# A decoder step's last quarter of gathered expert rows, summed in four column groups and folded at the end

## The edit

The last quarter now uses the four column groups as the prompt quarters do: head pair j sums into rows 32j to 32j+31 of the accumulator. After the last quad ScalarE and VectorE each copy one half of the 128x1024 accumulator to `head_parts` in SBUF, TensorE multiplies it with the 128x32 fold matrix (row r goes to token r mod 32) in two matmuls into two other banks, and VectorE adds those to the residual. The final norm is unchanged.

```diff
--- before.py
+++ after.py
@@ -328,6 +328,7 @@
         keysT = at(94.5, [2, P])
         keys = at(95.5, [2, P])
         fold = ident[:, 1, 0:NS]
+        head_parts = hn_a[:, 0]
         zw = at(119, [2, QW, NS])
         ring = [at(127 + 4 * i, [D]) for i in range(9)] + [at(187 + 4 * i, [D]) for i in range(RING - 9)]
         h_dot = bank[:, 2:4].rearrange("p a b -> p (a b)")
@@ -401,6 +402,7 @@
             sem, ("tk_gap", "tk_exp", "id_next", "idvf", "idv_done", "gelu_done", "w_done", "wv_done", "z_done",
                   "u_free", "v_free", "acc_free"))
         f_sqrt, f_out = sem("f_sqrt"), sem("f_out")
+        parts_out, parts_sum = sem("parts_out"), sem("parts_sum")
         h_in = sem("h_in")
         st_y = sem("st_y")
         stored, st_lat, st_pool = sem("stored"), sem("st_lat"), sem("st_pool")
@@ -1147,12 +1149,9 @@
                 first, final = (n % 4 == 0, n % 4 == 3) if n < QUARTERS - 1 else (True, True)
                 for c in range(2):
                     for j in range(4):
-                        prompt = n < QUARTERS - 1
-                        rows_out = slice(32 * j, 32 * j + 32) if prompt else slice(0, NS)
-                        last = pe.matmul(bank[rows_out, c], zw[:, n % 2, QW // 4 * j + m],
+                        last = pe.matmul(bank[32 * j:32 * j + 32, c], zw[:, n % 2, QW // 4 * j + m],
                                          ring[at_slot[j] % RING][:, c * 512:(c + 1) * 512],
-                                         start=(first and m == 0 and (prompt or j == 0)),
-                                         stop=(final and m == QW // 4 - 1 and (prompt or j == 3)))
+                                         start=(first and m == 0), stop=(final and m == QW // 4 - 1))
                 last.then_inc(v_free, 1)
 
             for unit in part(0):
@@ -1166,6 +1165,10 @@
                 for m in range(QW // 4):
                     bg.advance(PLACE["v", n, 4 * m + 3] - 1 - LAG)
                     weigh(n, m)
+            pe.wait_ge(parts_out, 2)
+            for c in range(2):
+                last = pe.matmul(bank[0:NS, 4 + c], fold, head_parts[:, c * 512:(c + 1) * 512], start=True, stop=True)
+            last.then_inc(parts_sum, 1)
 
 
         @block.scalar
@@ -1498,8 +1501,10 @@
                 if n < QUARTERS - 1:
                     bg.advance(PLACE["u", n, 18 if n == 0 else 16] - LAG)
                     picked_exp(n + 1)
-            for p in (TILES - 2, TILES - 1):
-                final_mean(p)
+            final_mean(TILES - 2)
+            act.wait_ge(v_free, v_quads(QUARTERS - 1, QW - 1))
+            copy(head_parts[:, 0:512], bank[:, 0]).then_inc(parts_out, 1)
+            final_mean(TILES - 1)
 
 
 
@@ -1960,9 +1965,14 @@
                         next(pieces, None)
             weights(QUARTERS - 1)
             spread(QUARTERS - 1)
-            for p in (TILES - 2, TILES - 1):
-                add_sum(p)
-                final_out(p)
+            add_sum(TILES - 2)
+            final_out(TILES - 2)
+            dve.wait_ge(v_free, v_quads(QUARTERS - 1, QW - 1))
+            dve.tensor_copy(head_parts[:, 512:D], bank[:, 1]).then_inc(parts_out, 1)
+            dve.wait_ge(parts_sum, 1)
+            y = hall[TILES - 1][0:NS]
+            tt(y, y, bank[0:NS, 4:6].rearrange("p a b -> p (a b)"), ALU.add).then_inc(acc_free, 1)
+            final_out(TILES - 1)
 
 
 # ---- launch: one core; inputs and outputs as the reference has them ----
```

## The program it belongs to

```python
def chunk(args):                       # 128 tokens, 128 picked experts each
    hc, ic, gc = args
    a = jax.nn.gelu(jnp.einsum('cd,ckd->ck', hc, peer_u[ic]), approximate=False)
    return jnp.einsum('ck,ckd->cd', gc * a, peer_v[ic])
...
y = h + peer_ffn(rmsnorm(h, lp['ffn_norm']), lp)
...
y_prompt = rmsnorm(yp, final_norm)
y_sample = rmsnorm(ys, final_norm)
```

## Baseline

| what | value |
|---|---|
| median of 3 timed runs | 2231.72 us (2226.97 to 2232.36) |
| the profiled execution, first to last instruction (span) | 2349.2 us |
| TensorE matmul busy | 1398.2 us, 60% of the span |
| VectorE busy | 1197.2 us, 51% |
| GpSimd busy | 1107.1 us, 47% |
| DMA, mean rate over the span | 293 GB/s |
| mean granted TensorE clock over the span | 0.766 of full |

### Its profile

The page is one execution under the profiler, slowest core; times in us unless marked ns, Lnnn a source line. Parts: engine busy times, 40 slices in busy tenths (PEclk is TensorE's granted clock), DMA queues, the critical chain, the costliest instruction groups (busy, mean ns, idle before and its releaser), DMA issues.

```text
span 2349.2 us, 22227 instructions
## 1 busy us (share of the span) xinstructions
PE 1398.2 (60%) x6922; PEld 805.4 (34%) x6922; DVE 1197.2 (51%) x2873; ACT 405.0 (17%) x1228; POOL 1107.1 (47%) x1225
## 2 busy tenths in 40 slices
PE   7997777999876487866567333332323333333358
PEld 5875545788765354533334100000000000000012
DVE  2104324511149785738567566576575675674400
ACT  2213223510112121102212201101101011011010
POOL 0004510000033365546666666666666666666663
PEclk9998997999988799877789655565556566555569
DMA  6214633045377799999999999999999999999996
GB/s 202 72 65 128 170 105 126 1 137 161 125 276 263 266 397 395 397 365 395 378 398 386 363 377 365 371 370 369 378 371 363 369 363 373 379 367 362 373 365 221
DMA packets 269164, 687.35 MB, mean 293 GB/s; under 512 B 36039, under 2 KB 119912, under 8 KB 269039
## 3 DMA queue, kind: packets, MB, share of 16 engines
q0 software_dynamic: 161792, 579.94, 65.4%
q1 hardware_dynamic: 107255, 106.00, 14.3%
HBM read 681.84 MB, written 4.18 MB: 292 GB/s over the span
## 4 chain that ended last, share of the span: by engine, by line
PE 26%; POOL 23%; issue 16%; DMA 13%; DVE 11%; SPq 4%; another core or an unknown queue 3%; ACT 2%; DVEq 2%; ACTq 0%; POOLq 0%
POOL arena L639 23%; PE bank L674 19%; DMA arena<-in_peer_u_dram,arena 8%; DVE arena L1899 6%; PE bank L1152 4%; DMA arena<-in_peer_v_dram,arena 3%; DVEq L1808 2%; PE bank L670 2%; SPq L510 1%; SPq L514 1%; SPq L511 1%; DMA arena<-in_x_sample_dram 1%; DMA arena<-in_w_mla_out_dram 1%; ACT arena L1183 1%
## 5 line engine op out<-in xcount | busy, mean ns | idle before, releaser
L1152 PE MATMUL bank<-arena 128*32 128x512 f32 x2176 | 477.7, 942 | 789.3 <-DMA arena<-in_peer_v_dram,arena 731.9
L1899 DVE CUSTOM_DVE_ANT_0 arena<-arena,bank 128x1024 f32<-128x1024 f32 x544 | 654.9, 1220 | 422.2 <-DMA arena<-in_peer_u_dram,arena 378.1
L639 POOL DMA_INDIRECT arena<-in_peer_u_dram,arena x544 | 520.1, 956 | 609.5 <-DVE arena L1845 363.7
L674 PE MATMUL bank<-arena 128*128 128x256 f32 (+7 forms) x2940 | 710.9, 400 | 86.5 <-DVE arena L1777 26.8
L639 POOL DMA_INDIRECT arena<-in_peer_v_dram,arena x544 | 516.7, 950 | 373.5 <-remote 146.3
L674 PEld LDWEIGHTS bank<-arena 128*128 128x128 f32 (+2 forms) x2940 | 546.9, 195 | 263.0 <-issue 117.8
L1152 PEld LDWEIGHTS bank<-arena 128*32 128x32 f32 x2176 | 97.8, 146 | 1132.8 <-issue 1131.9
L1183 ACT ACTIVATE arena<-bank 128x256 f32<-128x256 f32 (+12 forms) x321 | 124.8, 418 | 452.3 <-PE bank L674 154.9
L670 PE MATMUL bank<-arena 128*128 128x128 f32 (+4 forms) x766 | 121.2, 306 | 60.7 <-DMA arena<-in_cache_k_rope_dram 16.9
L1183 ACT ACTIVATE arena<-arena 32x8 f32<-32x8 f32 x544 | 115.8, 213 | 157.5 <-DVE arena L1913 80.5
L631 POOL DMA_DIRECT2D arena<-in_cache_kv_latent_dram x64 | 34.5, 539 | 227.7 <-issue 227.7
(11 more groups left out here) (154 smaller groups left out, 857.4 us busy)
## 6 DMA issues: line engine op xcount, KB each, us to landing
arena<-in_w_in_dram SPq DMA_DIRECT2D x30, 1024.0 KB, 5.8
arena<-in_w_peer_q_dram SPq DMA_DIRECT2D x16, 1024.0 KB
arena<-in_peer_u_dram,arena POOLq DMA_INDIRECT x544
arena<-in_peer_v_dram,arena POOLq DMA_INDIRECT x544
arena<-in_cache_kv_latent_dram POOLq DMA_DIRECT2D x64, 128.0 KB
arena<-in_cache_kv_latent_dram SPq DMA_DIRECT2D x64, 128.0 KB, 2.1
arena<-in_w_o_dram SPq DMA_DIRECT2D x8, 1024.0 KB
arena<-in_cache_mem_k_dram SPq DMA_DIRECT2D x8, 512.0 KB, 5.3
```

The lines of the kernel that those rows point to most:

```text
L639: pool.indirect_dma_start(out=ring[s % RING], out_offset=None, in_=table[0], in_offset=IndirectOffsetOnAxis(ap=ix, axis=0)).then_inc(land[ ...
L674: last = pe.matmul(dst, lhs(k), rhs(k), start=(k == 0), stop=(k == n - 1))
L1152: last = pe.matmul(bank[rows_out, c], zw[:, n % 2, QW // 4 * j + m], ring[at_slot[j] % RING][:, c * 512:(c + 1) * 512], start=(first and m ...
L1899: dve.tensor_tensor_reduce(ring[s % RING], ring[s % RING], h_dot, 1.0, 0.0, ALU.mult, ALU.add, act_a[:, n % 2, k:k + 1]).then_inc(u_free, 1)
```

## Forecast, written ahead of the run

Gathers bound the earlier quarters, TensorE's serial passes the last. Landing at 2326.7 us plus quad 2.8, copy 0.7, fold 2.4, handing over 0.2 gave 2332.8 against 2342.57 in the profile; predicted time 2221 us, range 2215 to 2227.

## On the chip

The kernel now needs 0.51% less time.

| kernel | median | runs | ratio to the kernel before |
|---|---|---|---|
| before | 2229.95 us | 6 (2226.97 to 2234.3) | |
| changed | 2219.39 us | 6 (2215.88 to 2225.52) | 0.9949 [0.9937, 0.9961] |

The medians lie 10.6 us apart, and the ratio of the runs is 0.9949, 0.51% less. Timed a second time, beside other runs of the kernel before, it took 2219.71 against 2232.66 us, ratio 0.9949 [0.9935, 0.9962].

A forecast was written before the change was run, and what follows sets the result against it.

The forecast's parts named there:

- The last quarter's 128 passes run one after another and the gathers wait for them.: Last quarter, kernel before: one column group makes TensorE the bound, 56.8 us for 128 passes, 7.1 us a quad.
- Four column groups make a quad short enough for the gathers to bound it.: Last quarter, changed kernel: its eight quads take 1.93 to 3.64 us of TensorE each, so they wait for gathers.
- The last landing comes seven more quads at 5.85 us behind the first.: Last quarter's gathers: seven more quads at 5.85 us each put the last landing at about 2326.7 us.
- faster gathers: Timed runs, 5% shorter than the profile: if gathers speed up as much, 5.55 us a quad, 2 us more saved.
- The memory sets that pace, at 362 to 379 GB/s.: Gathers near the end: a quad of 2.1 MB at 362 to 379 GB/s takes about 5.7 us.
- the way to a slower kernel: Last quarter: gathers at 7.4 us a quad and the clock at half end it 3 us later, 2235 us.
- The last quad at 2.8 us, the fold's four passes at 2.4.: Behind the last landing: last quad 1.93 to 3.64 us, say 2.8; four fold passes 1.8 to 3.4, say 2.4.
- The copy at 0.7 us on two engines.: Between last quad and fold: each half of the sums is copied on its own engine, 0.7 us.
- The whole gain is 10 to 12 us.: Kernel's end: about 10 us saved of the profiled execution, 2 us more if the timed runs' gathers are faster.

The follow-up runs named there:

- the second profile of the kernel before: The kernel before, without any edit, profiled again because the first profile's span was 5% above the timed runs: 2230.99 us, profile span 2229.3 us.

## Review

### Why the prediction was right, and where its sum was off

The main cause, as measured: in the last quarter the kernel was bound by TensorE's serial passes. With half of that quarter's gathers left out and all its passes kept, the kernel before took 2231.17 us beside 2233.27, a ratio of 0.9994 [0.9985, 1.0004], and its 128 passes took 57.2 us, where they took 56.6 with all gathers. With the same gathers left out of the changed kernel it took 2203.77 us instead of 2219.4 to 2219.7. So the change moved the bound from TensorE to the gathers, and it gained the difference of the two, less the fold, in the profiles: 56.6 us from first to last pass before, 41.5 us from first pass to the end of the fold after.

- *The last quarter's 128 passes run one after another and the gathers wait for them.* Right. In that quarter of the kernel before each fourth gather that GpSimd still had to issue waited 2.2 us or more for TensorE to free its slots; in the changed one none waited longer than 0.60 us. And with half of the passes left out of the kernel before, still in one column group, the time fell to 2216.89 us (0.9928).
- *Four column groups make a quad short enough for the gathers to bound it.* Right: 1.92 us at full clock against 7.1, a factor of 3.7, and 3.3 to 3.5 us where the granted clock was lower. The Trainium skill, page "TensorEngine Tiling (Array Packing)", section "Theoretical Speedup", gives up to 4x for one dimension of at most 32; the trace agrees, with 3.7.
- *The last landing comes seven more quads at 5.85 us behind the first.* This term was mis-sized: they took 36.9 us, 5.27 each. The forecast allowed 2 us for faster gathers; it was worth 4.1 (7 x 0.58). The 5.85 is a mean of nine intervals in the profile that the forecast rested on (span 2349.2 us): six took 5.1 to 5.2 us, as most do in the changed kernel, and three 7.0 to 7.7. Ahead of those three GpSimd waited for something that the profile marks as remote, and no later profile has such a wait.
- *The memory sets that pace, at 362 to 379 GB/s.* Misread for that profile: these rates are means over slices that hold such waits, and one stretch of 20 us moved 406 GB/s there. The pace of 7.4 us a quad, on which the way to a slower kernel rested, stands behind the same waits and did not come back.
- *The last quad at 2.8 us, the fold's four passes at 2.4.* Both came out lower in the changed kernel, 1.92 us each: the granted clock was full (1.00) in the 4.8 us that hold them, although it had gone up and down in the quads before. With the copies and the fold's matmuls left out it was 0.54 in the last quad, which took 3.43 us, so the caution was not idle.
- *The copy at 0.7 us on two engines.* Right: 0.69 us on VectorE beside 0.60 on ScalarE. The Trainium skill, page "TensorEngine Tiling (Array Packing)", section "PSUM Bottleneck", advises to use both engines to empty the accumulator; here the trace shows them starting in the same instant, at 2206.55 us, and the fold 0.81 us after the last quad.
- *The whole gain is 10 to 12 us.* The stretch itself saved 15.1 us, more than the forecast; the medians moved by 10.6 and, timed again, by 12.95 us. The prediction of 2221 us against 2219.4 therefore came close partly by luck, as two misses offset each other: the pace was taken too slow, and the last quarter started some 3 us later in the four profiles with four column groups (2167.1 to 2169.0 us) than in three with one (2163.4 to 2166.1), a shift that the forecast did not have. On average 2.7 of its 3.2 us are there at the first gather of the PEER block, before any changed instruction. But between the second profile of the kernel before and the two of the changed kernel it is 1.62 and 2.89 us, and only 0.15 and 0.95 of that are there at the first gather. Whether the change causes the shift stays open.

What bounds the last quarter now, the issuing of the gathers or their transfer, was not separated by a run: leaving gathers out relieves both at once. A quad lands each 5.0 to 5.1 us, save one at 6.3, while GpSimd needs 4 x 1.24 = 4.96 us to issue four gathers and 2.1 MB at 410 GB/s take 5.1 us. The trace of the changed kernel speaks for the transfers. In the interval of 6.3 us GpSimd went on issuing a gather each 1.24 us, but the DMA engines moved 0.52 MB more, the output of the tile that was done: 2.62 MB at 415 GB/s. And the last gather landed 10.23 us after its issue, the time of some eight transfers at that rate, so GpSimd was well ahead.

### What to carry to other kernels

In one column group, matmuls with 32 output rows ran one after another here, 0.44 us a pass (56.6 us for 128). Where several such sums go to the same rows, giving each its own column group and folding them once at the end paid: eight quads of 7.1 us shrank to 1.9 to 3.5 us each, for a fold of 2.7 us. But look at what arrives beside it: of the 3.7-fold shorter passes only the part down to the gathers' pace was gained, and one column group with half of the passes left out came to about the same time, 2216.89 us. And read a rate from more than one profile, above all when the profile's span differs from the timed runs, and look at the single intervals before their mean: six of the nine had the pace that most quads then had.

### What was not expected of the hardware

One execution of the kernel before spanned 2349.2 us where another spanned 2229.3. In the longer one GpSimd waited 59 times, 147.7 us in all, for something that the profile marks as remote; none of the seven other profiles has such a wait. The rate near the end was 362 to 379 GB/s with these waits in it and 403 to 410 without them.

TensorE's granted clock went between its two levels from one quad to the next when a quad was short and then waited: the same 16 records took 1.92 us (granted clock 1.00, 2.4 GHz) or up to 3.64 us (0.50, 1.2 GHz), while the unbroken 128 passes had a mean clock of 0.97. The last quad of the kernel took 1.92 us in one run and 3.43 in another, so the time behind the last landing varied by 1.5 us for the quad alone.
